# A convolution module's depthwise products on row halves, two at a time

### What does this kernel compute?

```python
def conformer_conv_module(u, w_pw1, b_pw1, dw_w, dw_b, ln_g, ln_b, w_pw2, b_pw2):
    h = u @ w_pw1 + b_pw1
    a, g = jnp.split(h, 2, axis=-1)
    h = a * jax.nn.sigmoid(g)
    h = causal_depthwise_conv(h, dw_w, dw_b)      # 31 taps for each of 1024 channels
    h = jax.nn.silu(layernorm(h, ln_g, ln_b))
    return h @ w_pw2 + b_pw2
```

### Which lines change?

Two taps go into one pass. A weight tile from the stream holds, in each row (one channel), the weight of tap k+1 on the diagonal and that of tap k 64 columns away. It is used in two products of 64 rows each, one for each half of the channels, into two banks. So each bank holds in 64 partitions the sum over the odd-numbered taps of its half, and in the other 64 the sum over the even-numbered ones, which belongs one token later; both are added to the tile from there by VectorE, four additions for a tile, the late half crossing partitions. For the last tile ScalarE copies the late halves out first, and VectorE adds them in one operation. TensorE's share becomes 24, 30, 30, 30 and 30 taps, the diagonals of ScalarE go, and ScalarE instead makes the first tap with the bias. The tap weights come with the weight stream, nine more blocks, rounded by GpSimd. Tile 2 is now centred after tile 5, and tile 4 counts to the first mean. The first tile's gate goes by halves of the tokens, and the second projection starts with products of the first tile's high part.

```diff
-TAPS = [0, 0, 0, 14, 18, 22, 22, 16]
+
+TAPS = [0, 0, 0, 24, 30, 30, 30, 30]
...
+    if CHUNK0["taps"] <= c < CHUNK0["p2"] + 4:
+        return False
...
-        diags = [(fh[:, a:a + P], fl[:, a:a + P]) for a in range(len(by_pe) * W, NT * T - P + 1, P)]
+
+        LN_ORDER = (0, 1, 3, 4, 5, 2, 6, 7)
...
-                def taps(i, k0=0, k1=K):
+                halves = (slice(0, 64), slice(64, 128))
+
+                def taps(i, k0, k1):
+
 
                     if k0 == 0:
-                        tap_bank[i] = bank(("tap", i), CB)
-                    b = tap_bank[i]
+                        a = {3: 0, 4: 2, 5: 4, 6: 0, 7: 2}[i]
+                        tap_banks[i] = bank(("tap", i, 0), (a,)), bank(("tap", i, 1), (a + 1,))
                     a0 = by_pe.index(i) * W
                     w.wait_ge(*at("xp_lo", i))
-                    for k in range(k0, min(k1, TAPS[i])):
-                        n = sum(TAPS[:i]) + k
-                        gh, gl = diags[n % len(diags)]
-                        w.wait_ge(*at("diag", i, k))
-                        e.matmul(b, gh, fh[:, a0 + k:a0 + k + T], start=k == 0, stop=False)
-                        e.matmul(b, gh, fl[:, a0 + k:a0 + k + T], start=False, stop=False)
-                        p = e.matmul(b, gl, fh[:, a0 + k:a0 + k + T], start=False, stop=k == TAPS[i] - 1)
-                        p.then_inc(*did(("tap", i, k), *((("sum", "tap", i),) if k == TAPS[i] - 1 else ())))
+                    for k in range(k0, k1, 2):
+                        wh, wl, c, ends = weights(("taps", 0, i, k))
+                        last = k == TAPS[i] - 2
+                        for n, (d, x) in enumerate(((wh, fh), (wh, fl), (wl, fh))):
+                            for r, b in zip(halves, tap_banks[i]):
+                                p = e.matmul(b, d[r, :], x[r, a0 + k + 1:a0 + k + 1 + T], start=k + n == 0, stop=last and n == 2)
+                        if ends or last:
+                            p.then_inc(*did(*([("used", c)] if ends else []), *([("sum", "tap", i)] if last else [])))
...
-                taps(3)
-                taps(4)
-                b = bank(("mean", 0), XB)
-                for i, (t, k0, k1) in enumerate(((5, 0, 8), (5, 8, 16), (5, 16, K), (6, 0, 6))):
-                    taps(t, k0, k1)
-                    w.wait_ge(*at("cv", i))
-                    p = token_sums(b, cv[i], one, i == 0, i == 3)
-                p.then_inc(*did(("sum", "mean", 0)))
-                taps(6, 6, 14)
+                    token_sums(var, tmp[LN_ORDER.index(i) % 4], one, i == LN_ORDER[0], i == LN_ORDER[7]).then_inc(
+                        *did(("vs", i), *((("sum", "var", 0),) if i == LN_ORDER[7] else ())))
+
+                taps(3, 0, 24)
+                taps(4, 0, 30)
+                taps(5, 0, 10)
+                mean0 = bank(("mean", 0), (6,))
+                for k, i in enumerate((0, 1, 3)):
+                    mean_of_first(i)
+                    taps(5, 10 + 2 * k, 12 + 2 * k)
+                taps(5, 16, 22)
+                mean_of_first(4)
+                taps(5, 22, 30)
                 w.wait_ge(*at("mean", 0))
-                spread(("mw", 0), small("mean", 0), XB)
-                taps(6, 14)
-                mean, var = bank(("mean", 1), XB), bank(("var", 0), XB)
-                for i in range(4):
-                    taps(7, 2 * i, 2 * i + 2)
+                spread(("mw", 0), small("mean", 0), (6,))
+                taps(6, 0, 30)
+                taps(7, 0, 4)
+                var = bank(("var", 0), (4,))
+                for k, i in enumerate((0, 1, 3, 4)):
                     squares_of(i)
-                for i in range(4, NT):
-                    taps(7, 4 * i - 8, 4 * i - 6)
+                    taps(7, 4 + 4 * k, 8 + 4 * k)
+                taps(7, 20, 30)
+                mean = bank(("mean", 1), (5,))
+                for i in LN_ORDER[4:]:
                     mean_of(i)
-                    taps(7, 4 * i - 6, 4 * i - 4)
                     squares_of(i)
                 w.wait_ge(*at("mean", 1))
-                spread(("mw", 1), small("mean", 1), XB)
+                spread(("mw", 1), small("mean", 1), (0,))
                 w.wait_ge(*at("var"))
-                for n in range(2):
-                    bank(("t", n), XB)
-                spread(("vw", 0), small("var"), CB)
+                bank(("t", 0), (1,))
+                bank(("t", 1), (7,))
+                spread(("vw", 0), small("var"), (2,))
...
-                linear([("p2", m) for m in range(4)], [pw2(m) for m in range(4)], list(range(8, 16)), y_at, CB, acc_bank)
+                        bank(("acc", "s3"), (0,))
+
+                linear([("p2", m) for m in range(4)], [pw2(m) for m in range(4)], list(range(8, 16)), y_at, B2, acc_bank, eager=True)
                 for m in range(4, NT):
-                    linear([("p2", m)], [pw2(m)], list(range(8, 16)), y_at, CB)
+                    linear([("p2", m)], [pw2(m)], list(range(8, 16)), y_at, B2)
...
-                def diagonals():
-                    for i, k in tap_list:
-                        n = sum(TAPS[:i]) + k
-                        gh, gl = diags[n % len(diags)]
-                        if n >= len(diags):
-                            w.wait_ge(*at("tap", *tap_list[n - len(diags)]))
-                        w.wait_ge(*at("wlo"))
-                        A(gh, ident, ACT.Copy, scale=V("dw_w", 8 * k + i))
-                        A(gl, ident, ACT.Copy, scale=wlo[:, 8 * k + i:8 * k + i + 1]).then_inc(*did(("diag", i, k)))
-                        yield
...
+                        A(cv[i], xp[i][:, K - 1:K - 1 + T], ACT.Identity, bias=V("dw_b", i),
+                          scale=V("dw_w", 8 * (K - 1) + i)).then_inc(*did(("cv0", i)))
+                sqrt_table()
+                for i in LN_ORDER[:-1]:
                     square(i)
+                w.wait_ge(*at("sum", "tap", NT - 1))
+                A(cgl[0][0:64, 1:T], ps("tap", NT - 1, 0)[64:128, 0:T - 1], ACT.Copy)
+                A(cgl[0][64:128, 1:T], ps("tap", NT - 1, 1)[0:64, 0:T - 1], ACT.Copy).then_inc(*did(("late",)))
...
+                for k, c in enumerate(TOKEN_HALVES):
+                    w.wait_ge(*at("cnh", k))
+                    A(ps("t", k)[:, c], cv[0][:, c], ACT.Tanh, bias=cols(hlb, 0), scale=cols(hg, 0)).then_inc(*did(("cyth", k)))
+                w.wait_ge(*at("sum", "tap", 7))
+                for k, c in enumerate(TOKEN_HALVES):
+                    w.wait_ge(*at("cyh", k))
+                    A(XH[:, 8, c], cv[0][:, c], ACT.Copy).then_inc(*did(("xhih", k), *((("xhi", "cv", 0),) if k else ())))
...
-                    if TAPS[i]:
-                        w.wait_ge(s_dve, n)
-                        w.wait_ge(*at("sum", "tap", i))
-                        TT(cv[i], cv[i], ps("tap", i), ADD).then_inc(*did(("cv", i), ("free", "tap", i)))
-                    ready.add(i)
-
-                ready = set()
+
+                def joined(i):
+
+                    w.wait_ge(*at("cv0", i))
+                    own()
+                    w.wait_ge(*at("sum", "tap", i))
+                    n = did.n
+                    rows = (slice(0, 64), slice(64, 128))
+                    for half, r in enumerate(rows):
+                        TT(cv[i][r, :], ps("tap", i, half)[r, :], cv[i][r, :], ADD).then_inc(*did())
+                        yield
+                    if i == NT - 1:
+                        w.wait_ge(s_dve, n + 2)
+                        w.wait_ge(*at("late"))
+                        TT(cv[i][:, 1:T], cgl[0][:, 1:T], cv[i][:, 1:T], ADD).then_inc(
+                            *did(("free", "tap", i, 0), ("free", "tap", i, 1), ("cv", i)))
+                        return
+                    for half, r in enumerate(rows):
+                        w.wait_ge(s_dve, n + 1 + half)
+                        TT(cv[i][r, 1:T], ps("tap", i, half)[rows[1 - half], 0:T - 1], cv[i][r, 1:T], ADD).then_inc(
+                            *did(("free", "tap", i, half), *((("cv", i),) if half else ())))
+                        yield
+
+                chains = [chain(i) for i in range(4)]
...
-                until(3)
-                more(14)
+                def join(i):
+                    for _ in joined(i):
+                        pass
+
+                more(2)
+                join(3)
+                more(8)
+                join(4)
+                more(4)
                 w.wait_ge(*at("sum", "mean", 0))
                 v = small("mean", 0)[:, 0:4]
                 TS(v, ps("mean", 0)[:, 0:4], 1.0 / (P * HALF), None, MUL).then_inc(*did(("mean", 0), ("free", "mean", 0)))
-                until(5)
+                more(3)
                 w.wait_ge(*at("sum", "mw", 0))
-                for i in range(HALF + 2):
+                for i in (0, 1, 3, 4):
                     centre(i)
-                    more(2)
-                for i in range(HALF + 2, NT):
-                    until(i)
+                join(5)
```

(153 more changed lines are left out.)

### What did one profiled run look like?

One profiled execution on the slowest core, in us unless ns is written; L12 is line 12 of the kernel. 1 busy time (PEld: TensorE's weight loads), 2 busy tenths in 40 slices (PEclk: granted clock), 3 DMA queues, 4 the chain that ended last, 5 costly groups with the idle time before them and its releaser, 6 DMA issues.

```text
span 2494.9 us, 31434 instructions
## 1 busy us (share of the span) xinstructions
PE 2447.0 (98%) x12915; PEld 1984.9 (80%) x12915; DVE 1243.4 (50%) x2048; ACT 922.6 (37%) x1537; POOL 1043.1 (42%) x480
## 2 busy tenths in 40 slices
PE   8999999999999999999999999999999999999999
PEld 6778887888888877888887888887767678788887
DVE  7776667554343897544434631224465544322222
ACT  3434444122223586122223232223566642222221
POOL 4344445544444302744444444443322234544443
PEclk9999999999999999999999999999999999999999
DMA  4112223554433201554423232322211123223332
GB/s 159 51 60 85 68 77 102 177 170 167 158 130 102 85 18 39 178 182 161 152 94 101 78 110 93 101 93 85 77 55 57 60 69 101 85 93 101 93 100 86
DMA packets 70990, 252.69 MB, mean 101 GB/s; under 512 B 8000, under 2 KB 8512, under 8 KB 70848
## 3 DMA queue, kind: packets, MB, share of 16 engines
q1 hardware_dynamic: 58752, 210.27, 26.1%
q10 hardware_dynamic: 12096, 40.42, 4.5%
HBM read 248.56 MB, written 2.10 MB: 100 GB/s over the span
## 4 chain that ended last, share of the span: by engine, by line
PE 90%; DVE 7%; ACT 2%; issue 1%; ACTq 0%; DVEq 0%
PE ps L526 27%; PE ps L527 27%; PE ps L528 27%; DVE tmpm L1476 1%; DVE arena L1476 1%; PE ps L583 1%; PE ps L772 1%; PE ps L774 1%; PE ps L773 1%; PE ps L568 1%; DVE XL L1485 1%; PE ps L544 1%; PE ps L926 1%; PE ps L859 1%; PE ps L916 1%
## 5 line engine op out<-in xcount | busy, mean ns | idle before, releaser
L2230 POOL TENSOR_TENSOR WL<-raw,WH 128x1024 fp32r<-128x1024 f32 x391 | 950.7, 2434 | 1211.4 <-ACT WH L966 1204.6
L526 PE MATMUL ps<-XH,WH 128*128 128x512 f32 x3148 | 1239.2, 394 | 15.2 <-DVE XL L1476 8.2
L527 PE MATMUL ps<-XL,WH 128*128 128x512 f32 x3148 | 1228.9, 390 | 0.0
L528 PE MATMUL ps<-XH,WL 128*128 128x512 f32 x3148 | 1228.5, 390 | 0.0
L526 PEld LDWEIGHTS ps<-XH,WH 128*128 128x128 f32 x3148 | 593.6, 189 | 148.3 <-DVE XL L1476 8.2
L528 PEld LDWEIGHTS ps<-XH,WL 128*128 128x128 f32 x3148 | 593.3, 188 | 124.8
L527 PEld LDWEIGHTS ps<-XL,WH 128*128 128x128 f32 x3148 | 593.9, 189 | 123.8 <-issue 2.2
L966 ACT ACTIVATE WH<-raw 128x1024 fp32r<-128x1024 f32 x306 | 322.4, 1057 | 730.2 <-PE ps L528 602.9
L1476 DVE SCALAR_TENSOR_TENSOR arena<-arena,ps 128x512 f32<-128x512 f32 x88 | 60.4, 687 | 513.9 <-ACT arena L1169 501.4
L2228 POOL CAST WH<-raw 128x1024 fp32r<-128x1024 f32 x85 | 93.0, 1094 | 218.8 <-PE ps L528 198.8
L1476 DVE SCALAR_TENSOR_TENSOR h<-ps,der,h 128x512 f32<-128x512 f32 (+1 forms) x106 | 77.7, 740 | 177.0 <-PE ps L528 177.0
(11 more groups left out here) (272 smaller groups left out, 1822.8 us busy)
## 6 DMA issues: line engine op xcount, KB each, us to landing
raw<-in_w SPq DMA_DIRECT2D x394, 512.0 KB, 3.3
arena<-in_w_mod ACTq DMA_DIRECT2D x72, 512.0 KB, 3.7
o_out<-h SPq DMA_DIRECT2D x8, 256.0 KB, 2.0
h<-in_x SPq DMA_DIRECT2D x4, 256.0 KB, 7.7
h<-in_x ACTq DMA_DIRECT2D x4, 256.0 KB, 6.3
raw<-in_w SPq DMA_DIRECT2D x2, 256.0 KB, 4.1
arena<-in_c ACTq DMA_DIRECT2D x1, 512.0 KB, 4.2
vec<-in_vec ACTq DMA_DIRECT2D x1, 295.5 KB, 9.8
```

Of the source, the lines that this page charges most:

```text
L526: e.matmul(b, wh, XH[:, x, :], start=i == 0, stop=False)
L527: e.matmul(b, wh, XL[:, x, :], start=False, stop=False)
L528: p = e.matmul(b, wl, XH[:, x, :], start=False, stop=i == len(slots) - 1)
L2230: e.tensor_tensor(lo, x, hi.bitcast(F32), SUB).then_inc(*did(("split", c)))
```

### How fast was the old version?

| | before |
|---|---|
| median time, three runs | 2498.39 us |
| profiled execution: time, span | 2496.7 us, 2494.9 us |
| TensorE busy | 2447.0 us (98%) |
| VectorE busy | 1243.4 us (50%) |
| ScalarE busy | 922.6 us (37%) |
| GpSimd busy | 1043.1 us (42%) |
| read from memory | 248.56 MB |
| chain that ended last | TensorE 90%, VectorE 7%, ScalarE 2%, issue 1% |

### Faster or slower?

New time over old: 0.9956, so close to no change.

The changed kernel takes 2486.72 us (median of four runs, 2486.26 to 2488.09) against 2498.21 us before (four runs). The medians differ by 11.5 us. The ratio is 0.9956, 0.44% less, with a 95% interval of 0.9941 to 0.9971.

A forecast was written before the change was run, and what follows sets the result against it. The prediction took TensorE to set the time, 98% of the span busy. From 2498.4 us it took 9.5 us for cheaper taps and 3 us for moved sums: about 2486 us, range 2479 to 2497.

The forecast's parts named there:

- A pair's price: TensorE's tap products: two half-row products overlap, 0.25 us a pair with allowance; 216 pairs take 54 us, 9.5 us less.
- Sums moved out of the taps: TensorE's tap stretch: sums moved into the wait at the stage's end leave it, saving about 3 us.
- The wait behind the taps: Last tap product to next projection: stays 9.3 us; longer joining costs about 1.5 us, halving the first tile's gate returns it.
- VectorE is not the limit: Convolution module: VectorE sheds 43 instructions at 0.57 us each, 24 us less, so it doesn't become the limit.
- The rival: Tap products: weight loads serialize the halves, 432 products take 99 us, 36 us more, about 2531 us; slower given 0.12.

### Why was the prediction right in its total, though steps of it missed?

The main cause of the gain is shown: two depthwise products on different row halves run side by side. In the changed kernel each pair starts together and the next one follows 0.23 us later, the same distance as a single full-row product's before. With both products of each pair put on the same half, nothing else changed, each took 0.23 us of its own at the full clock, and the kernel took 2581.86 us instead of 2486.72 us.

- **A pair's price.** The prediction read from the attention's half-row products (0.28 us each against 0.56 us for full rows of the same record length) that halves overlap, put a pair at 0.23 us, and then allowed 0.25 us for the doubled weight loads. The allowance was the mis-sized part: the two weight loads of a pair start together too and take 0.19 us, as one did before, and a pair cost 0.23 us. So 216 pairs stand in place of 276 full-row products, 60 x 0.23 = 13.8 us less, and not 9.5 us.
- **Sums moved out of the taps.** About 3 us were forecast. The tap stretch shrank by 16.05 us, from 71.88 to 55.83 us; less the 13.8 us that leaves some 2.2 us, a remainder that also holds whatever else changed between the taps.
- **The wait behind the taps.** This is the step that failed. The prediction had it unchanged at 9.3 us, with 1.5 us more for the joining given back by halving the first tile's gate. The halving did give back 1.5 us (from the scaling's start to the projection 958.01 - 953.82 = 4.19 us before, 946.45 - 943.79 = 2.66 us after). But the wait grew to 13.00 us, by 3.5 + 1.7 - 1.5 = 3.7 us. The reciprocal of the deviation started 3.5 us later after the last tap product (940.70 - 933.45 = 7.25 us against 952.39 - 948.67 = 3.72 us) and not 1.5, because the last joining addition took 2.56 us beside GpSimd's subtraction of a weight block: both read SBUF. With that addition's second operand in PSUM it took 0.69 us, the reciprocal started 938.71 - 933.47 = 5.24 us after the last tap product, 1.5 us later than before the change, as forecast, and the wait was 10.79 us. So the prediction left GpSimd's new work out of this wait. The 1.7 us go with the clock, which the prediction left out too: the 16 products that spread mean and deviation took 3.78 us instead of 2.13, at a granted clock of 0.50 instead of 1.00; TensorE had been short of work since the last tap.
- **Behind the wait** nothing was forecast, and 2.0 us were lost: 1.1 us in the projection's first twelve products, at a granted clock of 0.54 where it was 0.63 before, 0.45 us in a wait for a weight block, which ended at 971.75 us, and some 0.5 us whose cause stays open.
- **VectorE is not the limit**: it held. VectorE was idle for 6.1 us ahead of the last joining. The size was off: 43 instructions fewer were put at 0.57 us each, 24 us, from 14 instructions counted in 8 us; three of these are cut by the edges of the stretch, and the starts lie 0.64 us apart, which makes it 28 us. VectorE's busy time fell by only 18.9 us. Five instructions that took some 4.6 us longer beside GpSimd are a part of the difference; the rest stays open. And the relief was needed: with the pairs kept but 96 taps on TensorE (92 before the change, 144 in it) the kernel took 2519.77 us, 0.89% more than before the change, and TensorE waited 45.1 us for VectorE's tiles. Some 13 us of VectorE's time went to multiply-adds held up beside GpSimd there, which by an estimate would still leave about 2507 us. Cheaper taps alone brought nothing here; they let more taps move off a full VectorE.
- **The rival** (weight loads serialize the halves, 2531 us) did not come. With both products of each pair on one half, so without overlap, the kernel took 2581.86 us and not 2531 us, as the clock fell too.

So the forecast of 2486 us met 2486.72 us partly by luck, with misses that cancel in part: the pairs gave 4.3 us more than forecast, the moved sums 0.8 us less, and the wait and what follows it took 5.7 us that were not in the sum. By the traces the stage is 10.3 us shorter, where 12.5 us were forecast; the medians differ by 11.5 us, with an interval that holds both.

### What carries over to other kernels?

Where a product can be had from 64 rows, put two of them on the two row halves, and check in the trace that they carry one start; the distance between pairs, and not a record's length, is the price. Cheaper work on one full engine pays only as far as the other full engine is relieved with it, so move the split along with the price. And when GpSimd gets new work, look for VectorE instructions with two SBUF operands on the path: with one operand moved to PSUM, the addition here went from 2.56 us to 0.69 us.

### What did the runs show of the hardware that was not expected?

- With each pass issued as three products on one row half and then three on the other, the first product of the second half started together with the first of the first half (876.97 us), ahead of two that stand before it, and the kernel took 2486.68 us, the same as with the halves alternating.
- With all tap products on one half (from 876.9 us on), TensorE's granted clock fell from 1.00 to 0.50 (1.2 GHz) at about 927 us, just behind 96 channel sums of one column each, and was 0.50 until the last tap product at 1029 us, without a gap in TensorE's work; the cause was not tested. In the changed kernel, with both halves in use, it was 1.00 through the whole tap stretch.
- A VectorE addition of 511 columns took 2.56 us with two SBUF operands beside a GpSimd subtraction, and 0.69 us beside the same subtraction with one operand in PSUM.
